# RWKV scan: the nine z projection matmuls of a tile's period given to four of its seven slots instead of to all seven

### What does this kernel compute?

```python
z = h @ W['w_in_ab']                      # h is 1024 + 4 tokens x 1024
za, u = z[..., :D_A_PROJ], z[..., D_A_PROJ:]
zs = za + W['rwkv_mu'] * (za_prev - za)   # za_prev: the row of the token before
# RWKV-7 over time, 8 heads of 64; r, k, v, decay w, a come from zs
def step(S, inp):
    r_t, w_t, k_t, v_t, kk_t, a_t = inp
    sa = jnp.einsum('bhvk,bhk->bhv', S, kk_t)
    S = (S * w_t[:, :, None, :]
         - sa[..., None] * (kk_t * a_t)[:, :, None, :]
         + v_t[..., None] * k_t[:, :, None, :])
    return S, jnp.einsum('bhvk,bhk->bhv', S, r_t)
```

### What does the change do?

The number of z matmuls behind each stage of the young tile is changed; their sum for a tile stays at nine, and nothing else is edited.

```diff
 N_TILE, N_STAGE, TILE_LAG = TP // P, 13, 7
-FILL = (2, 1, 1, 1, 1, 1, 2, 0, 0, 0, 0, 0, 0)
+FILL = (3, 0, 2, 0, 2, 0, 2, 0, 0, 0, 0, 0, 0)
 S_TM, S_D2, S_D4, S_D8, S_F, S_L1, S_L2, S_M1, S_M2, S_XY, S_ZQ, S_C0, S_C1 = range(N_STAGE)
```

### What does the profiler show before the change?

How to read it: one execution, slowest core, us unless ns; L and a number is a source line. 1 busy time by engine, 2 the same in 40 slices (tenths; PEclk the granted TensorE clock), 3 DMA queues, 4 the chain that set the end, 5 groups by cost and what they waited for, 6 DMA issues and landing times.

```text
span 2687.4 us, 45244 instructions; the slowest of 8 cores (2667.3 to 2687.4 us)
## 1 busy us (share of the span) xinstructions
PE 2376.3 (88%) x19551; PEld 1947.9 (72%) x19551; DVE 1237.2 (46%) x2202; ACT 685.5 (26%) x1245; POOL 75.7 (3%) x134
## 2 busy tenths in 40 slices
PE   4889889889889897779889999999999799887696
PEld 2446546546455676758889999999999798655696
DVE  2244454454364277953355454545455710372211
ACT  3432232242333221123251211111112521131101
POOL 1000000000000210000000000000000000103000
PEclk9999989899899899889999999999999899978798
DMA  7310120120232230013101111111101000304694
GB/s 227 105 55 18 33 88 7 46 72 18 64 96 80 62 114 1 1 32 110 44 20 63 32 48 48 48 48 43 52 32 63 16 32 32 114 28 159 193 275 134
DMA packets 150650, 185.06 MB, mean 69 GB/s; under 512 B 4634, under 2 KB 139297, under 8 KB 150196
## 3 DMA queue, kind: packets, MB, share of 16 engines
q1 hardware_dynamic: 142568, 161.54, 19.3%
q0 software_dynamic: 6992, 19.99, 2.4%
q10 hardware_dynamic: 892, 0.65, 0.1%
HBM read 176.01 MB, written 6.14 MB: 68 GB/s over the span
## 4 chain that ended last, share of the span: by engine, by line
PE 75%; DVE 14%; ACT 5%; issue 3%; DMA 2%; ACTq 0%; DVEq 0%; POOL 0%; POOLq 0%
PE banks L745 72%; PE banks L749 3%; DVE x_buffer L1610 3%; DVE work L1604 2%; DVE mix_buffer L1604 2%; DVE w_lo L1604 1%; ACT work L2429 1%; DVE x_buffer L1604 1%; DVE h_buffer L1604 1%; DMA weight_ring<-in_w_ada 1%; DVE work L1610 1%; DMA weight_ring<-in_diff_w_qkv 1%; ACT L2429 1%; ACT work L2432 1%; DVE work L1613 1%
## 5 line engine op out<-in xcount | busy, mean ns | idle before, releaser
L1610 DVE SCALAR_TENSOR_TENSOR x_buffer<-banks,modT,x_buffer 128x684 f32<-128x684 f32 (+2 forms) x408 | 234.5, 575 | 135.8 <-PE banks L745 124.3
L745 PE MATMUL banks<-h_hi,w_hi 128*128 128x342 f32 (+1 forms) x1152 | 246.6, 322 | 22.4 <-DVE h_lo L1604 19.6
L745 PE MATMUL banks<-h_buffer,weight_ring 128*128 128x342 f32 (+1 forms) x672 | 241.2, 482 | 7.7 <-ACT h_buffer L2429 7.7
L745 PE MATMUL banks<-h_lo,w_hi 128*128 128x342 f32 (+1 forms) x1152 | 245.9, 322 | 0.0
L745 PE MATMUL banks<-h_hi,w_lo 128*128 128x342 f32 (+1 forms) x1152 | 245.9, 322 | 0.0
L1604 DVE TENSOR_TENSOR work<-work 128x1028 f32<-128x1028 f32 (+6 forms) x131 | 102.6, 783 | 270.8 <-ACT work L2429 267.2
L745 PE MATMUL banks<-weight_ring,condT 128*2 128x256 f32 x768 | 203.4, 410 | 18.0 <-DMA weight_ring<-in_w_ada 9.0
L745 PEld LDWEIGHTS banks<-h_hi,w_hi 128*128 128x128 f32 x1152 | 195.3, 190 | 25.7 <-issue 25.7
L745 PE MATMUL banks<-work 64*64 64x64 f32 (+8 forms) x2618 | 175.8, 260 | 36.7 <-DVE work L1613 22.2
L745 PEld LDWEIGHTS banks<-h_hi,w_lo 128*128 128x128 f32 x1152 | 195.6, 190 | 0.0
L745 PEld LDWEIGHTS banks<-h_lo,w_hi 128*128 128x128 f32 x1152 | 195.3, 190 | 0.0
(11 more groups left out here) (279 smaller groups left out, 3572.3 us busy)
## 6 DMA issues: line engine op xcount, KB each, us to landing
weight_ring<-in_w_ada SPq DMA_DIRECT2D x48, 1024.0 KB, 6.0
weight_ring<-in_w_up SPq DMA_DIRECT2D x32, 1024.0 KB, 6.1
weight_ring<-in_w_down SPq DMA_DIRECT2D x32, 1024.0 KB, 5.9
weight_ring<-in_diff_w_qkv SPq DMA_DIRECT2D x12, 1024.0 KB, 5.7
weight_ring<-in_w_out SPq DMA_DIRECT2D x8, 1024.0 KB, 8.2
weight_ring<-in_w_in_ab SPq DMA_DIRECT2D x12, 512.0 KB, 4.9
x_spill<-x_buffer SPq DMA_DIRECT2D x1, 4112.0 KB, 24.6
x_buffer<-x_spill SPq DMA_DIRECT2D x1, 4112.0 KB, 16.0
```

What stands on the lines that cost most here:

```text
L745: return nc.tensor.matmul(out, lhsT, rhs, start=start, stop=stop)
L1610: do(v.scalar_tensor_tensor(out=out, in0=x, scalar=s, in1=y, op0=o1, op1=o2), *steps)
```

### How fast was the old version?

| | before |
|---|---|
| time, median of 3 runs | 2706.67 us (2703.98 to 2708.68) |
| profiled execution: its time; span of its slowest core | 2689.19 us; 2687.4 us |
| busy in that span: PE, DVE, ACT | 2376.3 us (88%), 1237.2 us (46%), 685.5 us (26%) |
| chain that ended last: PE, DVE, ACT | 75%, 14%, 5% |
| granted TensorE clock, mean of that core | 0.933 |
| the second scan, 410 to 500 us: PE busy, DVE busy, ACT busy | 86.6, 43.4, 27.7 us of 90 |

### Faster or slower?

Run time went up by 1.6%.

| | before | after |
|---|---|---|
| time, median | 2705.44 us (2703.98 to 2708.68, 4 runs) | 2753.35 us (2744.22 to 2846.96, 4 runs; 2751.25 us without the highest) |
| ratio | | 1.0164, 95% interval 1.0135 to 1.0193 |
| profiled execution: slowest core's span | 2687.4 us | 2753.7 us |
| first tile of the first scan to the last of the fourth, all cores | 639.1 to 642.5 us | 678.1 to 679.9 us |
| from the start of that last tile to the end, all cores | 1825.9 to 1842.5 us | 1835.6 to 1866.7 us |

The change makes the kernel 46 to 48 us slower, more than twice the 20 us of the forecast and outside its range. On every core the scans take about 39 us more.

The account below looks back on a forecast made before the run. TensorE was taken to bound the scans; waits of 1.5 us against 0.57 us saved gave 0.9 us a tile, about 22 us over 24 tiles (13 us without the z pass), taken as 20 us: 2727 us, range 2706 to 2740 us.

Parts of the forecast that it names:

- TensorE is busy without a gap in the scans: In the scans, z matmuls cover the round trip through VectorE and ScalarE, so TensorE bounds the time from stage to stage.
- Fewer switches between the large and the small matmuls save 0.57 us a tile: Three single fills removed (2.31 us), three matmuls added to longer fills (1.74 us): 0.57 us saved a tile.
- The bare round trip, uncovered, costs 0.5, 0.5 and 0.1 us in slots 5, 3 and 1: Slots 1, 3 and 5 lose their cover, so TensorE waits for copies: 0.5 us in 5, 0.5 in 3, 0.1 in 1.
- A z pass ahead of an uncovered copy costs 0.4 us a tile more: In seven tiles of eight, a finished z chunk's 0.57 us VectorE pass precedes the young tile's copy: some 0.4 us a tile.
- 0.9 us a tile, 24 tiles, 22 us, and nothing else: Waits of 1.5 us against 0.57 us saved, over 8 tiles in each of three scans: about 22 us slower.
- The rival, that the copies come early enough and 13.7 us are gained: With less queued on VectorE, copies come earlier and only saved switches remain: 2693 us; faster by over 0.2% had chance 0.12.

### Why the change is slower, and why the forecast fell short

The main cause is that TensorE waits for copies in the three slots that were left without z matmuls, longest where the evacuation of a finished z chunk by ScalarE and VectorE (a z pass) is queued ahead of the copy. At full clock a tile takes 15.13 us instead of 14.08; TensorE waits 1.94 us of it instead of 0.56, and works 0.33 us less. The scans took 39 us more. In the three that changed, the 21 distances from one tile's start to the next are 31.8 us longer: 21 x 1.05 = 22 us at full clock, and some 9.7 us by the granted clock, which fell to half behind the longest waits. The three stretches from a scan's last tile to the next scan are 6.8 us longer; by the same 1.05 us a tile 3 us of that would be their last tiles', and some 4 us stay open.

That order of work decides the size is shown: with the z pass moved behind the young tile's copy in both kernels, the same redistribution costs 0.38 us a tile instead of 1.05, and the four scans take some 7 us more instead of 39. That the lost time is waiting is shown too: 0.86 us of products that nothing reads, put into a tile's uncovered slots, left its length at 15.13 us.

Point by point:

- *TensorE is busy without a gap in the scans.* It was not. Four tiles of seven before wait 0.5 to 1.25 us, each time behind a z pass; the 3.4 us in which TensorE was idle in the 90 us of the second scan (86.6 us busy, in the table of before) are such waits. The one tile whose rows were read has no wait.
- *Fewer switches between the large and the small matmuls save 0.57 us a tile.* The direction was right, the size was not: TensorE's busy time fell by 0.33 us a tile (13.52 to 13.19). The Trainium skill's page "TensorEngine Tiling (Array Packing)", section "Key Properties", says that changing the tiling mode drains the engine; that busy time falls with three fills fewer between the 64x64 products fits that, but no run here shows the drain by itself.
- *The bare round trip, uncovered, costs 0.5, 0.5 and 0.1 us in slots 5, 3 and 1.* Measured: 0.51 us, 0.43 us, and next to nothing in slot 1 unless a z pass is there. With the first tile of each scan, which waits 1.45 us, that is 1.0 us a tile where 1.1 was forecast. Right.
- *A z pass ahead of an uncovered copy costs 0.4 us a tile more.* Measured: 0.93 us a tile after (1.94 less 1.0); a pass holds VectorE for 0.57 to 1.34 us, and the forecast took 0.57 for all. But the kernel before already lost 0.56 us to such passes, so that the difference is 0.37 us. The size came out right by luck: two errors, the pass too short and the kernel before without waits, cancelled.
- *0.9 us a tile, 24 tiles, 22 us, and nothing else.* This is the step that failed. The tile's sum is near the 1.05 us measured; the step from there to the time is not. It put the clock at nothing without a reason: the added waits brought four to seven falls to half clock per core into the scans, each making a tile some 1.6 us longer (17.28 us against 15.71), about 9.7 us in all. With products that nothing reads in the waits, two falls were left per core, and the scans got 6 to 12 us shorter with each tile at full clock as long as before; with the z pass behind the copy, no wait was longer than 0.65 us and no fall was left between the tiles. With the stretches between the scans, the scans alone lost 39 us, more than the 33 us that the range allowed.
- *The rival, that the copies come early enough and 13.7 us are gained.* It did not happen: every tile waits.

The scans make 39 us of the 46 to 48. The rest, 7 to 9 us, lies outside them and stays open. The stretch behind the scans took 1825.9 to 1842.5 us before and 1835.6 to 1866.7 after, with a mean granted clock of 0.94 on every core before and of 0.92 to 0.93 after. The change does not touch it, and it varies: in one execution of the kernel with slot 5 alone uncovered it differed by 57 us between cores (1824.6 to 1881.4), and in one of the kernel before with only the z pass moved it took 1829.6 to 1863.9 us. Whether the change lowers the clock there the runs do not show.

### What carries over to other kernels?

Work that covers a round trip is worth most when it is spread: a slot needs only as much cover as its round trip takes, and a second matmul in the next slot does not cover the first one's. Before such work is moved, look at every tile of a cycle, not at one, for what else is queued on the engine that answers: a pass that is partly hidden behind a cover of 0.77 us shows as 1.2 to 1.9 us of waiting, in most tiles, without it. The first remedy is then the order on that engine, the urgent copy ahead of the pass, which here gave back 0.77 of the 1.05 us a tile; in the kernel before, where the matmuls were spread, the same reordering gained only 0.10 us a tile (14.08 to 13.98).

### What did the runs show of the hardware?

The granted clock of TensorE fell to half inside the scans although no wait there was longer than 1.9 us; after the change each fall came close to the end of a wait of 1.28 to 1.90 us, and with the z pass behind the copy, where the longest wait was 0.65 us, there was none between the tiles of a scan. But such a wait does not always bring a fall. Before, the two windows of a scan with one wait of 1.06 us, or of 1.25 to 1.61 us, kept the clock at 1.00 in 46 of 48 cases; after, the window with waits of 0.43, 1.28 and 0.51 us kept it in 2 of 24, and the one with 1.16, 0.43 and 0.51 us in all 24. With products that nothing reads in the waits, only the window with one wait of 1.53 us fell, in 16 of 24. What decides between these, the runs do not tell.
